# Two token blocks half a sequence apart on each core, and values weighed unit by unit

### What does this kernel compute?

```python
h = rmsnorm(x, norm_mix_pre)
proj = h @ w_in                                  # u_pool | q | k | v, 512 columns each
pool_out = multiscale_pool(u_pool, w_pool)       # trailing means over 2, 4, 8, 16 tokens
# stick-breaking attention, 8 heads of 64, every earlier key (strictly causal):
z = q @ k.T * 64 ** -0.5
log_1m_beta = where(key < query, log_sigmoid(-z), 0)
stick = reverse_cumsum_over_keys(log_1m_beta) - log_1m_beta
attn_out = where(key < query, exp(log_sigmoid(z) + stick), 0) @ v
x = x + rmsnorm(concat(norm(pool_out), norm(attn_out)) @ w_out, norm_mix_post)
up = causal_depthwise_conv(rmsnorm(x, norm_ffn_pre) @ w_up)   # width 3: needs two earlier tokens
x = x + rmsnorm((silu(gate) * val) @ w_down, norm_ffn_post)
```

### Which lines change?

Core c now owns two blocks of 128 tokens, c and c + 8 (half a sequence apart). The near block sees all eight key groups, the far one only the four oldest, so there are 48 pair units and eight halo units (one in the youngest group too, with one block's halo). Each block has its own halo of two tokens, so 260 columns stand where 258 did. Every unit now weighs its values alone: 128 queries of high weights and 128 of low weights side by side are the moving side, and both halves of the result are added one after the other. The halo's values are weighed with the halo weights stationary and 512 columns of values moving, and turned once at the end. The scales of the tokens (rstd) of groups 1 to 7 go to memory and come back as a broadcast load. The steps of the four youngest groups number five, with two key products in one step.

```diff
-    own = HALO + SUB
-    lead = POOL_LEAD + own
+    blocks = SUB // P
+    one = HALO + P
+    one_lead = POOL_LEAD + one
+    own, lead = blocks * one, blocks * one_lead
+    home = (n_sub // 2, 0)
...
+    def near(g):
+        return range(blocks) if g >= home[0] else range(1, blocks)
+
     units = []
     for g in range(n_sub):
         for p in range(pairs):
-            for t in range(blocks):
-                units.append((g, p, t, (t + 1) * P if g == 0 else SUB))
-            if p == 0 and g > 0:
-                units.append((g, None, 0, SUB))
+            for t in near(g):
+                units.append((g, p, t, SUB))
+            if p == (0 if g > 0 else pairs - 1):
+                units.append((g, None, 0, SUB if g > 0 else P))
-    closing = [u for u, (g, p, t, w) in enumerate(units) if p is None or t == blocks - 1]
+    closing = list(range(n_units))
...
-        work = [[("V", s, q)] for q in range(1 if s == 1 else 0, len(value_parts[s]))] + [[("K", s, p)] for p in range(pairs)]
-        if s >= 2:
-            work[-pairs].insert(0, ("R", s))
+        work = [[("V", s, q)] for q in range(1 if s == 1 else 0, len(value_parts[s]))]
+        if len(group) - len(work) < pairs:
+            work += [[("K", s, p), ("K", s, p + 1)] for p in range(0, pairs, 2)]
+        else:
+            work += [[("K", s, p)] for p in range(pairs)]
...
-    tail = [..., [("G", 3)], [("WP", 0)], [("WP", 1), ("WP", 2)],
+    tail = [..., [("G", 3)], [("H",), ("WP", 0)], [("WP", 1), ("WP", 2)],
...
-            wT = [m.sb(f"wT{i}", [P, 2 * blocks, 2, SUB], F32R) for i in range(2)]
-            haloT = m.sb("haloT", [P, blocks, heads, 2, HALO], F32R)
-            o_acc = m.sb("o_acc", [P, heads, own])
+            wT = [m.sb(f"wT{i}", [P, 2 * blocks, 2, P], F32R) for i in range(2)]
+            haloT = m.sb("haloT", [P, blocks, 2, halo_rows], F32R)
+            o_acc, o_halo = m.sb("o_acc", [P, heads, SUB]), m.sb("o_halo", [2 * halo_rows, d_attn])
...
+                def send_rstd(s):
+                    first = row_place(s)
+                    sp.wait_ge(recip_done, root_index[first] + 1)
+                    sp.dma_start(rstd_rows[s].rearrange("(b p) -> p b", p=P), stat[:, 2, first:first + blocks], allow_slow_non_contiguous=True).then_inc(rstd_out, 16)
+                def load_rstd(s):
+                    sp.wait_ge(rstd_out, 16 * s)
+                    if s >= 2:
+                        sp.wait_ge(kst_done, pairs * (s - 1))
+                    sp.dma_start(rstd_b[s % 2][:, :], rstd_rows[s].partition_broadcast(P)).then_inc(rstd_in, 16)
...
                 def add_output(v):
-                    acc = o_acc[:, 2 * p:2 * p + 2, HALO:]
-                    o = o_ps[v % 2].rearrange("p (e q) -> p e q", e=2)
-                    if g == 0:
-                        dve.tensor_copy(acc, o).then_inc(o_added, 1)
+                    acc = o_acc[:, 2 * p:2 * p + 2, t * P:(t + 1) * P]
+                    o = o_ps[v % 2].rearrange("p (e s q) -> p e s q", e=2, s=2)
+                    if g == home[t]:
+                        dve.tensor_copy(acc, o[:, :, 0, :]).then_inc(part_added, 1)
                     else:
-                        dve.tensor_tensor(acc, acc, o, ALU.add).then_inc(o_added, 1)
+                        dve.tensor_tensor(acc, acc, o[:, :, 0, :], ALU.add).then_inc(part_added, 1)
+                    dve.wait_ge(part_added, pair_count[v] + 1)
+                    dve.tensor_tensor(acc, acc, o[:, :, 1, :], ALU.add).then_inc(o_added, 1)
...
                 def queries(first, end):
-                            m = three(bank[:, 0:own], (wq_hi[:, k, ch], wq_lo[:, k, ch]), (x_hi[:, k, at], x_lo[:, k, at]), k == 0, k == kc - 1)
+                            m = three(by_token(bank[:, 0:own])[:, ::-1, :], (wq_hi[:, k, ch], wq_lo[:, k, ch]), (query_tokens(0, k), query_tokens(1, k)),
+                                      k == 0, k == kc - 1)
...
                 def weigh_values(v):
                     if p is None:
-                        for h in range(heads):
-                            for b in range(blocks):
-                                m = pe.matmul(o_ps[v % 2][:, h * 2 * HALO:(h + 1) * 2 * HALO], v_both[g % 2][:, b, h, :, :], haloT[:, b, h, :, :],
-                                              start=(b == 0), stop=(b == blocks - 1))
+                        nb = w // P
+                        for b in range(nb):
+                            for part in range(2):
+                                m = pe.matmul(o_ps[v % 2][0:2 * halo_rows, 0:d_attn], haloT[:, b, :, :], v_both[g % 2][:, b, :, part, :],
+                                              start=(b == 0 and part == 0), stop=(b == nb - 1 and part == 1))
...
                     for e in range(2):
                         for b in range(blocks):
-                            first = b * P if g == 0 else 0
-                            for part in range(2):
-                                m = pe.matmul(o_ps[v % 2][:, e * SUB + first:(e + 1) * SUB], v_both[g % 2][:, b, 2 * p + e, :, :],
-                                              slot[:, e * blocks + b, part, first:], start=(b == 0 and part == 0), stop=(b == blocks - 1 and part == 1))
+                            to, values = o_ps[v % 2][:, e * SUB:(e + 1) * SUB], v_both[g % 2][:, b, 2 * p + e, :, :]
+                            m = pe.matmul(to, values, slot[:, e * blocks + b, :, :], start=(b == 0), stop=(b == blocks - 1))
...
-        rows = laid(padded[c * SUB:c * SUB + seq])
-        position = np.arange(c * SUB - HALO, (c + 1) * SUB)
+        rows = laid(padded[c * P:c * P + seq])
+        position = np.concatenate([np.arange(first - HALO, first + P) for first in (c * P, half + c * P)])
```

More of the change, by code:

```diff
@@ L128, in build @@
             add_step[u + 3 - last_unit[n_sub - 2] - 1] = v
-    halo_step = max(j for j, v in add_step.items() if units[closing[v]][1] is None)
-    finish_at = {max(j, halo_step) + 1: units[closing[v]][1] for j, v in add_step.items() if units[closing[v]][1] is not None}
+    halo_turn = next(j for j, work in enumerate(tail) if ("H",) in work)
+    assert halo_turn > max(j for j, v in add_step.items() if units[closing[v]][1] is None)
+    finish_at = {max(j, halo_turn) + 1: units[closing[v]][1] for j, v in add_step.items() if units[closing[v]][1] is not None and units[closing[v]][2] == blocks - 1}
     finish_at = {j: p for j, p in finish_at.items() if j + 1 < len(tail)}
@@ L158, in build @@
             bank = (4, 5, 6, 7, 0, 1)[x[1] % 6]
-        elif x in (("SSP",), ("SSA",)):
+        elif x == ("SSP",):
+            bank = 2 + n_units % 2
+        elif x == ("SSA",):
             bank = 3
@@ L189, in build @@
             v_both = [m.sb("v_both0", [P, blocks, heads, 2, HEAD_DIM], F32R)]
-            kst = [m.sb(f"kst{i}", [P, SUB]) for i in range(2)]
-            rstd_b = [m.sb(f"rstd_b{i}", [P, SUB]) for i in range(2)]
+            kst_all = m.sb("kst_all", [P, 4 * SUB])
+            kst, rstd_b = ([kst_all[:, (2 * x + i) * SUB:(2 * x + i + 1) * SUB] for i in range(2)] for x in range(2))
             rstd_own = m.sb("rstd_own", [P, lead])
@@ L224, in build @@
                     wu_hi, wu_lo = [f_.sb("wu_hi0", [P, kc, P], F32R)], [f_.sb("wu_lo0", [P, kc, P], F32R)]
-                    u_sb = [f_.sb(f"u_sb{i}", [P, lead]) for i in range(2)]
+                    u_sb = [f_.sb("u_sb0", [P, lead])]
                 with ExitStack() as at_values:
@@ L250, in build @@
                 shares = b_.sb("shares", [P, n_u, own])
-                run = [b_.sb(f"run{i}", [P, lead]) for i in range(2)]
-                w_pool = b_.sb("w_pool", [P, n_u, P])
+                run = [kst_all[:, i * lead:(i + 1) * lead] for i in range(2)]
                 pooled = qst
@@ L338, in free_of, with x_first, x_source @@
                 return attn_root, 1
+            if kind == "H":
+                return halo_joined, 2
             return {"R": rstd_ready, "Q": qst_done, "U": u_done, "G": mp_lo_done, "WP": mixp_done, "WA": mix_scaled}[kind], i + 1
+        per = kc // 2
+        def x_first(s):
+            return per * (s + 1) if s else 0
         def x_part(i):
-            s, c = divmod(i, kc // 2)
+            s, c = i // per - (1 if i >= per else 0), i % per
             rows = slice(2 * c, 2 * c + 2)
+            if i // per == 1:
+                return xf_hi[:, rows, :], xf_lo[:, rows, :], one
             if s < n_sub:
[L347 to L350, removed]
+                at = slice(x_slot(s) * SUB, (x_slot(s) + 1) * SUB)
+                return x_hi[:, rows, at], x_lo[:, rows, at], SUB
+            return xo_hi[:, rows, :], xo_lo[:, rows, :], lead
+        def x_source(i):
+            rows = a["xT"][(i % per) * 2 * P:(i % per + 1) * 2 * P, :]
+            s = i // per - (1 if i >= per else 0)
+            if i // per == 1:
+                return rows[:, ctx // blocks - one:ctx // blocks].rearrange("(c p) t -> p c t", p=P)
+            if s < n_sub:
```

(118 more changed lines are left out.)

292 lines of the change are left out of this document (168 added, 124 removed).

### Where does the old version spend its time?

How to read it: one execution, slowest core, us unless ns; L and a number is a source line. 1 busy time by engine, 2 the same in 40 slices (tenths; PEclk the granted TensorE clock), 3 DMA queues, 4 the chain that set the end, 5 groups by cost and what they waited for, 6 DMA issues and landing times.

```text
span 597.8 us, 10783 instructions; the slowest of 8 cores (593.8 to 597.8 us)
## 1 busy us (share of the span) xinstructions
PE 561.2 (94%) x3902; PEld 522.1 (87%) x3902; DVE 446.7 (75%) x732; ACT 369.0 (62%) x685; POOL 219.5 (37%) x331
## 2 busy tenths in 40 slices
PE   5999999999999999999988898779799999999996
PEld 4888898989989899898988787779799999988884
DVE  2588877678777787777888998988998777754444
ACT  4687678457684576844656667554857566643442
POOL 3005536344362543623327744530245343440000
PEclk9999899999999999999999889979899999999999
DMA  7962331013210122110153213818575555554511
GB/s 215 286 185 65 112 106 56 18 36 107 70 57 17 50 93 72 58 53 0 56 177 109 53 41 85 255 64 276 154 234 177 182 177 177 181 173 130 186 35 70
DMA packets 30323, 69.43 MB, mean 116 GB/s; under 512 B 2752, under 2 KB 13248, under 8 KB 30272
## 3 DMA queue, kind: packets, MB, share of 16 engines
q1 hardware_dynamic: 30272, 68.76, 37.2%
HBM read 67.70 MB, written 1.05 MB: 115 GB/s over the span
## 4 chain that ended last, share of the span: by engine, by line
PE 32%; DVE 9%; issue 3%; ACT 3%; DMA 2%; POOL 2%; SPq 0%; DVEq 0%; ACTq 0%; POOLq 0%
PE o_ps L1737 7%; PE wT_ps L1737 7%; PE pj_ps L1737 6%; PE pj_ps L1806 5%; PE z_ps L1806 5%; DMA up_f<-in_w_up 2%; DVE stick L1049 1%; DVE wo_lo L1113 1%; DVE xo_lo L960 1%; POOL run L1400 1%; DVE a_f L1119 1%; DVE x_own L1302 1%; POOL weight L1379 0%; DVE wT L1062 0%; ACT beta L707 0%
## 5 line engine op out<-in xcount | busy, mean ns | idle before, releaser
L1379 POOL TENSOR_TENSOR weight<-beta,stick 128x512 f32<-128x512 f32 (+2 forms) x71 | 74.3, 1046 | 163.0 <-issue 103.4
L1049 DVE TENSOR_TENSOR_SCAN stick<-z_ps,carry,beta 128x256 f32<-128x256 f32 (+1 forms) x128 | 86.7, 718 | 4.6 <-ACT z_ps L708 3.6
L1480 PE MATMUL pj_ps<-x_hi,wk_hi 128*128 128x256 f32 x224 | 65.8, 294 | 1.2 <-DVE v_both L991 1.2
L1481 PE MATMUL pj_ps<-x_lo,wk_hi 128*128 128x256 f32 x224 | 63.9, 285 | 0.0
L1482 PE MATMUL pj_ps<-x_hi,wk_lo 128*128 128x256 f32 x224 | 63.8, 285 | 0.0
L1464 POOL TENSOR_TENSOR f_f<-conv,conv 128x256 f32<-128x256 f32 x22 | 30.7, 1394 | 89.6 <-ACT conv L924 55.6
L722 ACT ACTIVATE wT<-wT_ps 128x512 fp32r<-128x512 f32 (+1 forms) x64 | 37.4, 585 | 32.7 <-PE wT_ps L1657 31.9
L1062 DVE TENSOR_TENSOR wT<-wT_ps,wT 128x512 fp32r<-128x512 f32 (+1 forms) x64 | 42.8, 669 | 13.0 <-ACT wT L722 12.0
L1362 POOL TENSOR_TENSOR x_lo<-x_f,x_hi 128x512 fp32r<-128x512 f32 (+2 forms) x30 | 36.0, 1200 | 38.4 <-ACT x_hi L644 38.4
L778 ACT ACTIVATE up_hi<-up_f 128x1024 fp32r<-128x1024 f32 x30 | 31.7, 1058 | 28.5 <-PE o_ps L1737 15.9
L1008 DVE TENSOR_TENSOR k_both<-kst,k_both 64x256 fp32r<-64x256 f32 x64 | 26.9, 420 | 27.5 <-ACT k_both L685 27.0
(11 more groups left out here) (321 smaller groups left out, 1753.6 us busy)
## 6 DMA issues: line engine op xcount, KB each, us to landing
up_f<-in_w_up SPq DMA_DIRECT2D x30, 512.0 KB, 4.7
xn<-in_x_rows SPq DMA_DIRECT2D x14, 512.0 KB, 3.5
up_f<-in_w_down SPq DMA_DIRECT2D x14, 512.0 KB, 4.5
x_f<-in_xT SPq DMA_DIRECT2D x24, 256.0 KB, 2.8
mix<-in_w_up SPq DMA_DIRECT2D x12, 512.0 KB, 4.2
wo_f<-in_w_out SPq DMA_DIRECT2D x16, 256.0 KB, 2.7
mix<-in_w_down SPq DMA_DIRECT2D x6, 512.0 KB, 4.5
w_st<-in_w_v SPq DMA_DIRECT2D x8, 256.0 KB, 7.3
```

Of the source, the lines that this page charges most:

```text
L1049: last = dve.tensor_tensor_scan(stick[u % 2][rows, e, SUB - w:SUB][:, ::-1], rest[:, ::-1], beta[u % 2][rows, e, 0:w], start, ALU.mult, AL ...
L1379: pool.tensor_tensor(unit_view(weight[u % 2], u, 0, w), unit_view(beta[u % 2], u, 0, w), unit_view(stick[u % 2], u, SUB - w + 1, w), ALU.m ...
L1480: pe.matmul(bank, w_hi, m_hi, start=first, stop=False)
L1481: pe.matmul(bank, w_hi, m_lo, start=False, stop=False)
```

### What were the times without the change?

| what | value |
|---|---|
| time, median of 3 runs (lowest to highest) | 600.31 us (599.94 to 604.71) |
| span of the profiled execution, slowest core | 597.8 us |
| spans of the eight cores | 593.8 to 597.8 us |
| granted TensorE clock, mean of a core | 0.978 to 0.991 |
| TensorE busy | 561.2 us (94%), 3902 matmuls |
| VectorE busy | 446.7 us (75%), 732 instructions |
| ScalarE busy | 369.0 us (62%), 685 instructions |
| GpSimd busy | 219.5 us (37%), 331 instructions |
| moved by DMA | 69.43 MB, 116 GB/s |

### Did it help?

The edit cost 11.9% of the run time.

| what | before | after |
|---|---|---|
| time, median (lowest to highest) | 600.99 us (599.94 to 604.71), 4 runs | 674.67 us (669.03 to 679.78), 4 runs |
| ratio after to before, 95% interval | | 1.119 (1.113 to 1.126) |
| span of the profiled execution, slowest core | 597.8 us | 667.0 us |
| spans of the eight cores | 593.8 to 597.8 us | 658.4 to 667.0 us |
| granted TensorE clock, mean of a core | 0.978 to 0.991 | 0.914 to 0.937 |

A forecast was written before the change was run, and what follows sets the result against it. TensorE was taken to bound the key groups, VectorE the tail. From 33 us less TensorE work, 4 us of adds, 2 at the start, 5 of stalls and 3 more were given back, leaving about 19 us: 581 us, range 569 to 593.

The forecast's parts named there:

- 5 us of stalls: Youngest groups: five steps, not nine, must fit the same loads, roots and the scale through memory, key products doubled up: 5 us.
- The strongest counter-case: Youngest groups wait some 6 us each for scales and bank releases, tail stretches 10: 607 us; slower by over 1% got 0.05.
- The gain on TensorE: Removed pair units, cheaper halo values and scales not spread on TensorE: 33 us less TensorE work, nearly all where it bounds.
- The four units that went from such a group: Youngest four key groups: each removed unit is 12 x 0.136 = 1.6 us; twelve whole units about 20 us.
- Halo values: Four wide matmuls per group replace 112 tiny ones costing 13.7 us: 8 us go, the new halo unit takes back 1.5.
- the spread: Spreading the scales leaves TensorE in six of eight groups: 4 of 5.3 us saved.
- What is given back: Costs against the TensorE gain: VectorE adds 4 us, start 2, stalls 5, fuller VectorE, halo join and extra columns 3.
- The start: The far block's extra tokens at the start, where DMA is the limit, cost 2 us.
- VectorE in the last group and the tail: Two dependent adds per unit, 0.4 us each: +4 us per older group, hidden in three, 4 us paid in the last.
- fuller VectorE, the halo join and the two columns: Fuller VectorE in the middle groups, the halo join and two more columns in each up product: 3 us.

### Why was the prediction wrong?

The forecast was 581 us (569 to 593) and faster; the kernel took 674.7 us, against 601.0 before.

In what follows a key group is 256 keys, projected in one stretch of the kernel, and a unit is the attention of one pair of heads and 128 queries to one group.

**The main cause** is the store of the token scales (rstd) to memory, which the sum of the prediction never priced as a transfer: the scale that "now goes through memory" stood only as one of several reasons for 5 us of stalls in all. The scales lie one per partition, so 256 of them go out as 256 elements of 4 bytes. In the changed kernel the load behind such a store was issued 7.9 to 19.7 us after it, seven times over. With a kilobyte of ones stored as two rows of 512 bytes in its place, at the same point and with the same waits, the distance was 1.2 to 3.1 us and the span fell from 667.0 to 606.9 us: 60 of the 69 us that lie between the spans after and before (667.0 and 597.8) are this store. (The two ran on chips where the kernel before took 601.0 and 599.6 us.) The kernel before, given only this trip through memory, went from 606.9 to 672.0 us. Two things happen at once. The key scaling and every later load wait, since the queue is in order and its next entry waits for the store. And with that wait taken away the kernel still took 652.2 us, where without the store it took 620.0: loads issued behind the store landed up to 20.7 us after their issue.

The Trainium skill, page "DMA: Bandwidth & Descriptors", section "Rules for kernel authors", says that a transfer whose last dimension is not contiguous lowers to one descriptor per element; the trace agrees with it: the changed kernel has 4912 packets under 512 B and the one without the store 3008, and 7 x 256 = 1792 of the difference are the scales, one packet each. The table "Specifications" of the same page of the Trainium skill says that below 512 B the DMA engine reads, modifies and writes; no run here separates that from the number of elements, since the two-row store changed both.

**The strongest counter-case** was the right mechanism at the wrong size: it named the scales' trip through memory as the way to 607 us, with some 6 us in each of the four youngest groups and 10 us in the tail. The store cost (changed kernel against the two-row store, group by group) 15.3, 19.9 and 10.5 us in groups 1 to 3, 0.2 in group 4, 2.0 in group 5 and 14.3 us in group 6. Group 6 was outside the counter-case: the trip holds up the loads of later groups too, though it cost almost nothing in groups 4 and 5. The tail did not stretch: it took 84.7 us in the changed kernel, where it had taken 84.9.

**The gain on TensorE** was forecast as 33 us. Both kernels were cut where the projection of each key group begins. Without the slow store (ones stored as two rows, span 606.9 us against 597.8) the stretches of groups 2, 3 and 4 took 30.6, 33.4 and 30.7 us in place of 37.5, 37.3 and 37.4: 17.5 us. The four units that went from such a group were priced 1.6 us each by a mean over all matmuls, in which the 512-column products of the value projection weigh; by the distances between the starts of its own instructions a unit takes 1.35 us (before, the eight of a group had 3.9 us of scores, 2.8 of transposes and 4.1 of values). Halo values gave 0.8 us a group, not over 1, and the spread 0.45. In the older groups little came. Group 6 took 37.1 us in place of 37.4: TensorE was busy 0.85 us less (36.42 for 37.27; the 32 side-by-side value matmuls follow each other at about 139 ns where the old ones did at 129), and it waited 0.7 us for VectorE, where it had no such wait before.

**What is given back** was forecast at 14 us and came, in the same kernel, to 29, and this is why the kernel is slower than before even with a cheap store:

- The start was priced 2 us and took 8.4 more until group 1 (47.4 to 55.8 us). Four more parts of x, the far block's, are loaded and split by ScalarE and GpSimd between the weights; TensorE's waits ahead of group 1 grew from about 8 to 15 us, and ScalarE's for the query weights from 0.7 to 6.9 us. No run left these parts out, so that they are the cause is not shown.
- The stretch of group 1 took 43.7 us in place of 37.3. TensorE waited 4.7 and 3.3 us for the low parts of the last two query blocks: with one unit per pair of heads, the third and fourth pair come as third and fourth unit, not as fifth and seventh. No run tried another order.
- Group 5 took 46.2 us in place of 37.2; 6.9 us are TensorE's wait behind a token row, which is issued behind two loads that themselves wait for a buffer. With that row moved ahead, this group fell from 45.8 to 38.8 us in the kernel that spreads the scales on TensorE. This was missed altogether.
- VectorE in the last group and the tail was priced 4 us, and the two took 5.5 more (39.9 for 36.2, 86.7 for 84.9). The size of the adds was right: a pair's add of 0.66 us became four of about 0.4. In group 7 VectorE was busy 4.4 us more (32.1 for 27.7), and TensorE's waits for it grew from 0.6 to 2.9 us. In the tail VectorE was busy only 1.4 us more; what took the 1.8 us there stays open.

17.5 us gained against 8.4 + 6.4 + 9.0 + 3.7 + 1.8 lost, and 0.3 gained in group 6, leaves 11.5 us at the start of the MLP: 404.1 us against 392.6. The MLP itself, with 260 columns for 258, took 202.8 us in place of 205.2, so of the 3 us named for fuller VectorE, the halo join and the two columns nothing shows in group 6 or in the MLP. So the failed steps are three: the transfer behind the scales, with 60 us; the gain on TensorE, 17.5 us in the stretches of groups 2 to 4 in place of 33 in all; and the price of the start, of group 1 and of the loads' order, 24 us in place of the 7 named for start and stalls. With the scales spread by TensorE and that row moved ahead the kernel took 608.4 us, ratio to the kernel before 1.016 (1.010 to 1.021): the work saved on the far block is real, but none of the kernels tried was faster than the one before.

### What carries over to other kernels?

A small transfer is not priced by its bytes alone: a kilobyte stored seven times cost 60 us in all as 256 elements each, against the same bytes as two rows each. Values that lie one per partition are better spread on chip, as the kernel before does, or turned into rows before they are stored (no run here measured that turning). When a change takes work from the engine that sets the pace, the loads, roots and buffer releases that were hidden behind this work keep their length: list for every shortened stretch what must arrive in it and what stands ahead of it in the same in-order queue, and price that first. A unit of work is priced from the distances of its own instructions in the timeline, not from a mean over a mixed stretch.

### What did the runs show of the hardware?

- A store of 1 KB as 256 elements of 4 bytes, two from each partition, kept the next dependent transfer of its queue back by 7.9 to 19.7 us (median 17.7); as two rows of 512 bytes, from two partitions, by 1.2 to 3.1 us. Whether the number of elements, their size below 512 bytes, their neighbouring addresses or the number of partitions makes it so slow was not tried.
- Transfers issued behind such a store on the same queue were late even when nothing waited for it: token rows with a median of 3.5 us landed after up to 20.7 us. Parts of x in the changed kernel, where the load waited for the store, had a median of 4.4 us and a longest of 20.0; with the two-row store 2.9 and 8.5.
- The granted TensorE clock was lower in stretches with long stalls, though not in every one: in groups 1 and 2 of the changed kernel, where TensorE was busy 61% and 66% of the time, its mean was 0.80, a mixture of the levels 2.4 and 1.2 GHz; in group 4, where it never paused, it was 1.00, and in group 7, where it was busy 87% of the time, 1.00 too. With the two-row store group 2 had 1.00, and the same 203 matmuls were busy for 30.52 us in place of 33.40. So of the 19.9 us by which this group was longer, 2.9 were the clock and the rest the waits.
